# A program order built with DMA queues in its estimate, for a hybrid decoder layer

## The edit

The `w_in` weights, 40 blocks, lie in 24 slabs, three for each group of channels (two, two and one block), where they lay in 20 slabs of two blocks that neighbouring groups shared. In the model, a DMA starts when its queue and its data allow and lands after 2500 ns plus its bytes at 325 bytes a ns; each weight slab has a landing time, for which the generators wait. The stores and loads of the residual in the `w_o` step and the stores after the first FFN are put aside (`defer`) and issued in the program when the model has their data ready; a `w_o` group waits until its staging load should have landed. The other DMA calls give their size (`kb=`) in place of a time.

```diff
-            for s in range(20):
-                plan.append(("win", s, 2048))
+            for s in range(24):
+                plan.append(("win", s, 2048 if s % 3 < 2 else 1024))
...
+DMA_BPNS = 325.0
+DMA_LAT = 2500.0
...
-    def dma(self, queue, semkey, out_buf, in_buf, out_ap, in_ap, extra_reads=(), extra_writes=(), ns=None):
+    def dma(self, queue, semkey, out_buf, in_buf, out_ap, in_ap, extra_reads=(), extra_writes=(), kb=None):
         reads = _flat([in_buf] + list(extra_reads))
         writes = _flat([out_buf] + list(extra_writes))
         self._waits(queue, reads, writes)
         self.eng[queue].dma_start(out=out_ap, in_=in_ap).then_inc(self.sem[semkey], 16)
         self.cnt[semkey] += 16
         tok = (semkey, self.cnt[semkey])
-        if ns is not None:
-            start = max([0.0] + [b.tw for b in reads] + [max(b.tw, b.tr) for b in writes])
+        if kb is not None:
+            issue = max([self.t[queue]] + [b.tw for b in reads] + [max(b.tw, b.tr) for b in writes]) + 600.0
+            self.t[queue] = issue
+            land = self.transfer(issue, kb * 1024.0 / DMA_BPNS)
             for b in reads:
-                b.tr = max(b.tr, start + ns)
+                b.tr = max(b.tr, land)
             for b in writes:
-                b.tw = start + ns
+                b.tw = land
         self._record(tok, reads, writes)
         return tok
+
+    def transfer(self, issue, ns):
+        wait = 1.0
+        if self.dma_busy > self.t["pe"]:
+            wait = 2.0
+            self.dma_busy += ns
+        return issue + DMA_LAT + wait * ns
...
+    def w_land(self, key, commit):
+        tr = self.tr
+        n = self.n_land
+        kk = (key[1], key[2])
+        ne = PLAN[self.pidx[kk]][2]
+        issue = self.use_t[n - NSLOT + 1] if n >= NSLOT - 1 else 6000.0 + 600.0 * n
+        c = self.n_used.get(kk, 0)
+        nbytes = ne * 128.0 * (4.0, 6.0, 2.0)[min(c, 2)]
+        if not commit:
+            return max(tr.dma_busy, issue) + nbytes / DMA_BPNS + DMA_LAT
+        self.n_used[kk] = c + 1
+        self.use_t.append(tr.t["pe"] + MM_NS * ne / 128.0)
+        self.n_land += 1
+        tr.dma_busy = max(tr.dma_busy, issue) + nbytes / DMA_BPNS
+        return tr.dma_busy + DMA_LAT
+
+    def w_ready(self, tile, kind, idx):
+        key = (tile, kind, idx)
+        if key in self.w_buf:
+            return self.w_buf[key]
+        return self.w_land(key, False)
+
     def slab(self, tile, kind, idx):
+        key = (tile, kind, idx)
+        if key not in self.w_buf:
+            self.w_buf[key] = self.w_land(key, True)
+        b, ap = self.slab_at(tile, kind, idx)
+        b.tw = self.w_buf[key]
+        return b, ap
+
+    def slab_at(self, tile, kind, idx):
         key = (tile, kind, idx)
         if self.dry:
             if not self.reqs or self.reqs[-1] != key:
                 self.reqs.append(key)
-            return self.b_slot[0], self.slots[0]
+            return Buf(None), self.slots[0]
...
+    def defer(self, ready, fn):
+        self.dq.append((ready, self.dseq, fn))
+        self.dseq += 1
+        self.dq.sort(key=lambda x: x[:2])
+
+    def issue(self, until):
+        while self.dq and self.dq[0][0] <= until:
+            self.dq.pop(0)[2]()
...
             self.flush(tr.t["pe"])
+            self.issue(tr.t["pe"])
...
+                elif self.dq and self.dq[0][0] <= tr.t["dve"]:
+                    self.issue(tr.t["dve"])
...
-                yield ("f", lambda: tr.ready(u) if left[0] == 0 else INF)
+                yield ("f", lambda: max(tr.ready(u), self.w_ready(t, "gu%d" % which, f)) if left[0] == 0 else INF)
...
-                yield ("d", lambda: tr.ready(self.b_act))
+                yield ("d", lambda: max(tr.ready(self.b_act), self.w_ready(t, "dn%d" % which, 2 * d)))
...
-                    p = q % NH
-                    tr.dma(self.hq(), "pst%d" % (2 * p + d // 4) + self.hq(), self.b_hs[t][d - 3], h[d - 3], self.hs[t, :, d - 3:d + 1, :],
-                           self.hT[p][:, d - 3:d + 1, :], extra_reads=h[d - 2:d + 1],
-                           extra_writes=self.b_hs[t][d - 2:d + 1], ns=5000.0)
+                    self.defer(tr.ready([h[d]]), lambda d=d, q=q, t=t, h=h: self.store_h1(q, t, h, d))
...
+    def store_h1(self, q, t, h, d):
+        p = q % NH
+        self.tr.dma(self.hq(), "pst%d" % (2 * p + d // 4) + self.hq(), self.b_hs[t][d - 3], h[d - 3],
+                    self.hs[t, :, d - 3:d + 1, :], self.hT[p][:, d - 3:d + 1, :], extra_reads=h[d - 2:d + 1],
+                    extra_writes=self.b_hs[t][d - 2:d + 1], kb=1024)
+        if d == KC - 1:
+            self.f1_out.add(t)
+            self.stored[q] = self.tr.ready([], h)
...
-        sbuf, st = self.slab(tile, "win", c // 2)
-        ci = c % 2
+        sbuf, st = self.slab(tile, "win", 3 * (c // 5) + (c % 5) // 2)
+        ci = (c % 5) % 2
...
-            yield ("tail", lambda: tr.ready(u))
+            yield ("tail", lambda: self.w_ready(t, "win", 3 * j + 1))
...
-        S = {}
+        S = self.wo_stage
         for i in range(2):
             S[i] = self.stage_load(t, i, 1)
+
+        def put(i, hst, si):
+            self.stage_store(t, i, hst, si)
+            if i + 2 < KC:
+                self.defer(tr.ready([], [hst]), lambda: get(i + 2))
+            if i == KC - 1:
+                self.m_out.add(t)
+
+        def get(i):
+            S[i] = self.stage_load(t, i, 1)
         for i in range(KC):
-            yield ("wo", lambda: tr.ready(mm))
+            yield ("wo", lambda: max(tr.ready(mm), tr.ready([S[i][0]])) if i in S else INF)
             hst, si = S.pop(i)
             sbuf, st = self.slab(t, "wo", i // 2)
             ci = i % 2
@@ -1008,10 +1085,7 @@
             tr.op("dve", lambda E: E.scalar_tensor_tensor(
                 out=hst.ap, in0=ps.ap, scalar=0.5, in1=hst.ap, op0=ALU.mult, op1=ALU.add),
                 reads=[ps, hst], writes=[hst], cost=690)
-            self.stage_store(t, i, hst, si)
-            if i + 2 < KC:
-                S[i + 2] = self.stage_load(t, i + 2, 1)
-        self.m_out.add(t)
+            self.defer(tr.ready([hst]), lambda i=i, hst=hst, si=si: put(i, hst, si))
```

More of the change, by code:

```diff
@@ L83, in pack_weights @@
             w = inp["w_in"][0]
-            parts = [_kchunks(w, M1_SEQ[2 * idx + ci] * 128).reshape(128, -1) for ci in range(2)]
+            c0 = 5 * (idx // 3) + 2 * (idx % 3)
+            parts = [_kchunks(w, M1_SEQ[c0 + ci] * 128).reshape(128, -1) for ci in range(ne // 1024)]
             out[:, o:o + ne] = np.concatenate(parts, axis=1)
@@ L201, in __init__ @@
         self.fill = None
+        self.dma_busy = 0.0
         self.once = set()
@@ L448, in _program @@
         self.st_i = [0, 0]
+        self.w_buf = {}
+        self.n_land = 0
+        self.use_t = []
+        self.n_used = {}
+        self.dq = []
+        self.dseq = 0
         self.late = deque()
@@ L472, in _setup @@
         src = self.xT.rearrange("(k p) t -> p k t", p=128)
-        tr.dma("act", "misc", self.b_vecs, Buf(None), self.vecs[:], self.vecs_d[:], ns=3000.0)
+        tr.dma("act", "misc", self.b_vecs, Buf(None), self.vecs[:], self.vecs_d[:], kb=164)
         gates = []
@@ L476, in _setup @@
             gates.append(tr.dma("sp" if k % 2 == 0 else "act", "xc%d" % k, self.b_h[0][k], self.b_xsrc,
-                                self.hT[0][:, k, :], src[:, k, 0:T], ns=4000.0 + 800.0 * k))
+                                self.hT[0][:, k, :], src[:, k, 0:T], kb=256))
         self.x_gate = gates[4:]
@@ L495, in load_h @@
             tr.dma(self.hq(), "xld%d" % p + self.hq(), self.b_h[p][0], self.b_xsrc, self.hT[p][:, :, :], src,
-                   extra_writes=self.b_h[p][1:], ns=10000.0)
+                   extra_writes=self.b_h[p][1:], kb=2048)
         else:
             tr.dma(self.hq(), "xld%d" % p + self.hq(), self.b_h[p][0], self.b_hs[t][0], self.hT[p][:, :, :], self.hs[t],
-                   extra_reads=self.b_hs[t][1:], extra_writes=self.b_h[p][1:], ns=10000.0)
+                   extra_reads=self.b_hs[t][1:], extra_writes=self.b_h[p][1:], kb=2048)
     def stage_load(self, t, k, side):
@@ L505, in stage_load @@
         b.gen += 1
-        self.tr.dma(self.hq(), "sld%d" % i + self.hq(), b, self.b_hs[t][k], self.stage[i][:], self.hs[t, :, k, :], ns=3500.0)
+        self.tr.dma(self.hq(), "sld%d" % i + self.hq(), b, self.b_hs[t][k], self.stage[i][:], self.hs[t, :, k, :], kb=256)
         r = Ref(b, b.gen)
@@ L510, in stage_store @@
     def stage_store(self, t, k, r, i):
-        self.tr.dma(self.hq(), "sst%d" % i + self.hq(), self.b_hs[t][k], r, self.hs[t, :, k, :], self.stage[i][:], ns=3500.0)
+        self.tr.dma(self.hq(), "sst%d" % i + self.hq(), self.b_hs[t][k], r, self.hs[t, :, k, :], self.stage[i][:], kb=256)
     def write_back_first(self, kk):
         return False
-    def slab(self, tile, kind, idx):
+    def w_land(self, key, commit):
[18 more added lines that the diff above has]
+        return self.w_land(key, False)
```

(32 more changed lines are left out.)

## The program it belongs to

```python
D_MODEL = 1024; BATCH = 8; SEQ = 4096; D_FF = 2816; CONV_A = 31; CONV_B = 3
def swiglu(x, w_gate, w_up, w_down):
    return (jax.nn.silu(x @ w_gate) * (x @ w_up)) @ w_down

h = h + 0.5 * swiglu(rmsnorm(h, ffn1_norm), ffn1_w_gate, ffn1_w_up, ffn1_w_down)
u = rmsnorm(h, mix_norm)
a_val, a_gate, b_B, b_C, b_x, g_a, g_b = jnp.split(u @ w_in, SPLITS, axis=-1)   # 7 x 1024 columns
a = causal_depthwise_conv(a_val * jax.nn.sigmoid(a_gate), a_dw_w) + a_dw_b      # 31 taps
y_a = jax.nn.silu(layernorm(a, a_ln_g, a_ln_b)) @ a_w_out
y_b = (b_B * causal_depthwise_conv(b_C * b_x, b_conv_w)) @ b_w_out              # 3 taps
m = jax.nn.sigmoid(g_a) * y_a + jax.nn.sigmoid(g_b) * y_b
h = h + m @ w_o
h = h + 0.5 * swiglu(rmsnorm(h, ffn2_norm), ffn2_w_gate, ffn2_w_up, ffn2_w_down)
out = rmsnorm(h, final_norm)
```

## Baseline

| | |
|---|---|
| time, median of 3 runs | 3428.69 us (3423.88 to 3438.66) |
| the profiled execution's own time, its span | 3427.06 us, 3425.5 us |
| spans of the 8 cores | 3401.1 to 3425.5 us, granted TensorE clock 0.957 to 0.960 |
| TensorE matmul (PE) | 3075.6 us busy, 90% |
| TensorE weight loads (PEld) | 1374.1 us busy, x13952 |
| VectorE (DVE) | 2462.3 us, 72% |
| ScalarE (ACT), GpSimd (POOL) | 865.9 us, 25%; 251.1 us, 7% |
| DMA | 620.72 MB, mean 181 GB/s |

### Profiler output for the unedited kernel

How to read it: one execution, slowest core, us unless ns; L and a number is a source line. 1 busy time by engine, 2 the same in 40 slices (tenths; PEclk the granted TensorE clock), 3 DMA queues, 4 the chain that set the end, 5 groups by cost and what they waited for, 6 DMA issues and landing times.

```text
span 3425.5 us, 44533 instructions; the slowest of 8 cores (3401.1 to 3425.5 us)
## 1 busy us (share of the span) xinstructions
PE 3075.6 (90%) x13673; PEld 1374.1 (40%) x13952; DVE 2462.3 (72%) x3440; ACT 865.9 (25%) x1559; POOL 251.1 (7%) x461
## 2 busy tenths in 40 slices
PE   7978799889976998699997999879989999999977
PEld 3433344334432443244443444334434443444433
DVE  3257698778866887598886998768889378895232
ACT  2121223123311323123312232123222321322021
POOL 1111001101111000110001000000000000000000
PEclk9989899999998999899998999999999999999978
DMA  9999759969996577697556456564564655545542
GB/s 187 176 232 206 213 140 210 210 187 206 195 213 162 185 185 213 184 212 226 167 160 186 129 165 200 158 200 148 163 205 133 206 174 176 191 152 181 180 144 88
DMA packets 180262, 620.72 MB, mean 181 GB/s; under 512 B 20672, under 2 KB 20800, under 8 KB 176960
## 3 DMA queue, kind: packets, MB, share of 16 engines
q1 hardware_dynamic: 121312, 400.61, 37.5%
q0 software_dynamic: 58000, 216.04, 29.9%
q10 hardware_dynamic: 720, 1.22, 0.1%
HBM read 623.02 MB, written 105.91 MB: 213 GB/s over the span
## 4 chain that ended last, share of the span: by engine, by line
PE 66%; DMA 23%; DVE 4%; issue 4%; SPq 0%; ACT 0%; another core or an unknown queue 0%; POOL 0%; DVEq 0%; POOLq 0%; ACTq 0%
PE ps L396 66%; DMA hst<-hs 8%; DMA hs<-hst 5%; DMA wslot<-wpack 4%; DMA hT<-hs 2%; DVE acc L396 2%; DMA outT<-hT 1%; DMA hs<-hT 1%; DMA wbf<-wslot 1%; DMA hT<-xT 1%; DVE hT L396 1%; SPq L396 0%; DVE uM L396 0%; DVE rstdX L396 0%; DVE hst L396 0%
## 5 line engine op out<-in xcount | busy, mean ns | idle before, releaser
L396 DVE SCALAR_TENSOR_TENSOR acc<-abuf,vecs_sb,acc 128x512 f32<-128x512 f32 x1920 | 1434.3, 748 | 131.7 <-DVE acc L396 5.5
L396 PE MATMUL ps<-uF,wslot 128*128 128x512 bf16 x5518 | 1253.1, 383 | 65.6 <-DVE hst L396 19.8
L396 PE MATMUL ps<-uM,wslot 128*128 128x512 bf16 x3513 | 818.4, 388 | 85.0 <-DVE hst L396 34.4
L396 PEld LDWEIGHTS ps<-uF,wslot 128*128 128x128 bf16 x5632 | 553.6, 98 | 740.3 <-issue 90.2
L396 PE MATMUL ps<-act,wslot 128*128 128x512 bf16 x2760 | 628.9, 382 | 22.4 <-DMA wslot<-wpack 12.5
L396 PEld LDWEIGHTS ps<-uM,wslot 128*128 128x128 bf16 x3584 | 355.2, 100 | 528.1 <-issue 125.5
L396 ACT ACTIVATE fp<-ps 128x512 f32<-128x512 f32 x512 | 302.6, 595 | 999.9 <-PE ps L396 945.3
L396 DVE TENSOR_TENSOR act<-fp,ps 128x512 bf16<-128x512 f32 x352 | 238.5, 682 | 254.3 <-PE ps L396 225.2
L396 PEld LDWEIGHTS ps<-act,wslot 128*128 128x128 bf16 x2816 | 275.8, 98 | 359.1 <-issue 34.1
L396 ACT ACTIVATE sq<-hT 128x512 bf16<-128x512 f32 x252 | 156.0, 624 | 702.5 <-DVE hT L396 592.4
L396 PE MATMUL ps<-acc,wslot 128*128 128x512 bf16 x1007 | 241.6, 388 | 27.0 <-DVE hst L396 24.8
(11 more groups left out here) (42 smaller groups left out, 1073.9 us busy)
## 6 DMA issues: line engine op xcount, KB each, us to landing
wslot<-wbf SPq DMA_DIRECT2D x504, 512.0 KB, 4.2
wslot<-wpack POOLq DMA_DIRECT2D x168, 512.0 KB, 12.9
wslot<-wbf SPq DMA_DIRECT2D x192, 352.0 KB, 3.3
wbf<-wslot SPq DMA_DIRECT2D x84, 512.0 KB, 10.0
hst<-hs POOLq DMA_DIRECT2D x120, 256.0 KB, 5.0
wslot<-wpack POOLq DMA_DIRECT2D x64, 352.0 KB, 9.1
hs<-hst POOLq DMA_DIRECT2D x64, 256.0 KB, 3.9
hT<-hs POOLq DMA_DIRECT2D x8, 2048.0 KB, 11.0
```

What stands on the lines that cost most here:

```text
L396: ins = getattr(E, meth)(*a, **kw)
```

## On the chip

The kernel now needs 3.2% less time.

The kernel after takes 3329.18 us, median of 4 runs, beside 3426.28 us for the kernel before on the same chip; the ratio is 0.9684, 95% interval 0.9596 to 0.9772. At that ratio 108 us are saved, 78 to 138 by its interval. The profiled execution took 3302.81 us, with a span of 3301.1 us, and its cores were granted a clock of 0.968 to 0.972 (before 0.957 to 0.960).

What follows compares the result with a forecast made beforehand. The prediction took TensorE, with 13,952 weight loads, to bound the kernel; savings of 75 + 38 = 113 us on its path gave 3429 - 113 = 3316 us, 8 times in 10 between 3220 and 3410 us.

Steps and rivals of the forecast that it cites:

- TensorE's waits for the residual add of the w_o step: TensorE's 84.0 us of waits for the w_o step on the residual tile, expected nearly gone, 75 us saved.
- its waits for ScalarE's squares: TensorE's 113.4 us of waits for squares, with VectorE held by residual loads behind them; a third, 38 us, saved.
- no longer block the GpSimd queue: Claim that loads and stores of the w_o step would stop blocking GpSimd's queue; no size of its own.
- The slower end that was feared: w_o spread to 5 us a group holds accumulator slots, 25 us longer per tile: about 3495 us; slower by over 0.5%, 0.12.
- nearly 5 us a group: Pace of w_o groups through two staging buffers before: load, add, store of 5.0 + 0.7 + 3.9 us.
- The first 300 us: Opening stretch, DMA engines busy 0.99 of the time, about 48 us lost; the same bytes must still come.
- The 3180 us taken for TensorE's best: Whole kernel's 13,952 weight loads at the good stretches' 1316 in 300 us; some 248 us less than now.
- the 200 us left over: Loss remaining outside the first 300 us, said to agree with TensorE's two waits of 113.4 and 84.0 us.

## Looking back

### Why the prediction was right

It forecast 3316 us, faster, by 113 us: 75 from TensorE's waits for the residual add of the w_o step, and 38, a third, from its waits for ScalarE's squares. At the measured ratio of 0.9684, 108 us were saved (78 to 138 by its interval). The direction and the main cause held, and the first of the two terms; the second did not, and that the sum still came out so near is in part luck, since other waits fell in its place.

- **The main cause is the w_o step.** Before, its eight groups of a tile were put in the program at once, though two staging buffers set their pace, so TensorE and VectorE, which take their programs in order, stood behind adds whose residual had not landed. With that part of the change alone on the kernel before, the kernel takes 0.9686 of its time (3335 us), about as much as the whole change gives (0.9684, and 0.9622 when measured again, with an interval of 0.9517 to 0.9726); with all of the change but that part, 0.9975, and TensorE waits 88.3 us for the add, as before (84.0). After the change it waits 12.3 us: 71.7 us saved of the 75 forecast.

- **How it acts: work in between, and not a faster w_o.** From the first add of a tile to its eighth it took 47.0 us before and 53.6 us after, on average over the tiles. What changed is that TensorE has FFN matmuls between the groups, two groups and then 48 others. With only the gate, one changed line that lets a group wait for its load in the model, the wait for the add fell to 22.6 us, though VectorE stood as long for residual loads as before (196.2 + 93.6 us against 190.0 + 109.6); the runs took 3361 and 3375 us. Stores and loads issued when the model has their data ready, on top of it, with the same programs on all engines but GpSimd, shortened VectorE's waits to 217 to 253 us in sum on the four cores of one die and the runs to 3335 us. That they "no longer block the GpSimd queue", as the prediction has it, was too strong: after the change that queue still stood 477.9 us for the adds whose results it stores (524.3 before).

- **The slower end that was feared rested on a wrong premise.** It had the w_o step spread from 1.8 to 5 us a group and holding the accumulators 25 us longer per tile. But 47.0 us from the first to the eighth add is 6.7 us a group: the step was slower than that already, and only the matmuls were early. The sum of a load, an add and a store, shared by two buffers, nearly 5 us a group, was too small. After the change the step did grow, by 6.6 us a tile, and TensorE's wait for the add fell all the same.

- **The step that failed: a third of the 113.4 us of waits for ScalarE's squares.** The prediction put VectorE, held up by residual loads, behind them, and expected better estimates to take 38 us off. They rose to 144.5 us. In the trace only 44.1 of the 113.4 us had VectorE behind ScalarE's square; 51.6 us stood behind the loads of the tile on which the FFN works (`hT`), which the prediction did not look at. After the change VectorE's part is 4.4 us, and that of these loads 110.3 us, with one wait of 35.7 us at the last tile. With the w_o part alone the squares take 96.5 us (101.4 on that core before), with no wait over 13.1 us; with all but the w_o part 107.9 us, of which 83.4 us behind these loads. So most of the growth comes with the rest of the change, and the wait at the last tile only with both together; which piece of the rest does it, the runs do not show.

- **What took the place of this term.** TensorE waited 5.8 us for cast weights where it had waited 32.3, 17.9 us for the FFN's activations where it had waited 29.3, and less for some of VectorE's tiles. Its waits in all fell by 313.5 - 210.9 = 102.6 us. The span fell by 124.4. The other 21.8 us agree with a granted clock that rose from 0.957 to 0.970: in the trace 258 weight loads came about 0.43 us ahead of the next before, and 161 after, where most are 0.22 us apart, and 97 x 0.21 us is about 20 us.

- **The first 300 us** were rightly left out of the sum: 1104 weight loads before, 1059 after, with the DMA engines busy for 0.98 of the time.

- **The 3180 us taken for TensorE's best**, at the rate of 1316 weight loads in 300 us, were not its best: the kernel after has a stretch with 1391. So it was chance that the 200 us left over agreed with two waits of 113.4 and 84.0 us; all of TensorE's waits came to 313.5 us. The sum did not rest on it, as the waits gave the size.

- **The other parts are small.** Without the weights' landing times the kernel after takes 3346 us, 0.9721, with 26.0 us of waits for cast weights against 5.8. With the 20 shared slabs of w_in it took 3297 us in a single run, so the new slabs are not the cause of the gain.

### What to carry to other kernels

When a program order is built by a model, the work that waits for a transfer must wait for it in the model too; a group that is put in early because its matmul inputs are there holds up everything behind it on two engines that take their programs in order. Here one line that gates it got roughly half to two thirds of the gain (0.9791, beside 0.9622 for the whole change on the same chip and 0.9686 for the w_o part on another). To size such a change, take the bottleneck engine's own wait for that step, not the idle time of the engine that it waits behind: with the gate alone VectorE's waits for residual loads stayed at 196.2 + 93.6 us, and the kernel was some 2% faster. And follow such a wait one step further back before a share of it is put on a cause: of the waits for the squares, less than half had VectorE behind them.

### What the runs showed of the hardware

**A short wait cost TensorE more than its own length.** In the kernel before it stood 6.08 us for a square, until 1086.42 us. From 1086.81 us on ten weight loads, one a matmul, came 0.43 us apart, where those ahead of the wait had come 0.22 us apart. A second wait followed, 2.00 us for cast weights; then some came 0.22 us apart, from 1094.99 us on again 0.43, and from 1097.97 us on 0.22 (timeline of PEld: start, busy, instruction, count, idle before):

```profile
1087.23 0.15 PEld L396 LDWEIGHTS ps<-act,wslot 128*128 128x128 bf16 x1 [0.28 <-issue]
...
1093.49 1.21 PEld L396 LDWEIGHTS ps<-act,wslot 128*128 128x128 bf16 x7 [2.70 <-issue]
...
1097.97 2.08 PEld L396 LDWEIGHTS ps<-uF,wslot 128*128 128x128 bf16 x10 [0.28 <-issue]
```

The granted clock of these stretches (the number behind the five engines) was 0.50, the level of 1.2 GHz, then 0.93, mostly that of 2.4 GHz, and 0.50 again:

```profile
1086.00:1091.00 5.00, 4.58 (x11) 1.68 (x12) 4.57 (x8) 1.50 (x3) 0.66 (x2) 0.50 1.01 300
1091.00:1095.00 4.00, 2.00 (x9) 0.64 (x8) 1.25 (x2) 0.00 (x0) 0.00 (x0) 0.93 0.16 24
1095.00:1098.00 3.00, 2.78 (x8) 1.04 (x8) 0.56 (x1) 0.00 (x0) 0.00 (x0) 0.50 0.00 0
```

With 16 matmuls 0.21 us longer each, the two waits cost an estimated 3.4 us on top of their own 8.1 us.

The Trainium skill, "TensorE: Matmul & The Clock Gate", section "Loop structure matters more than you think", says that a long wait for a DMA between matmuls drops the clock to half; the trace agrees, here with a wait that began at VectorE.

**On GpSimd's queue, a transfer that waited for its data held up those behind it.** At the last tile of the kernel after, GpSimd's queue held two output stores ahead of the residual's (timeline of POOL and DVE: start, us, instruction, idle before and its releaser):

```profile
3113.13 0.63 DVE L409 SCALAR_TENSOR_TENSOR hst<-ps,hst 128x512 f32<-128x512 f32 x1
...
3118.26 0.77 POOL L409 DMA_DIRECT2D outT<-hT  x1 [8.67 <-DVE hT L409]
3123.61 0.76 POOL L409 DMA_DIRECT2D outT<-hT  x1 [4.58 <-DMA outT<-hT]
3124.36 0.56 POOL L409 DMA_DIRECT2D hst<-hs  x1
3124.91 0.56 POOL L409 DMA_DIRECT2D hs<-hst  x1
3130.99 0.69 DVE L409 SCALAR_TENSOR_TENSOR hst<-ps,hst 128x512 f32<-128x512 f32 x1 [11.93 <-DMA hst<-hs]
```

The add at 3113.13 us was over at 3113.76, and its store was issued at 3124.91, behind the second output store, which waited for the first to land. The load ahead of it, issued at 3124.36, could have gone at 3112.57, when the store out of its buffer landed. VectorE then stood 11.93 us for this load, and this is part of TensorE's longest wait, 35.7 us, in which no FFN work was left. The Trainium skill, "DMA: Bandwidth & Descriptors", section "Anatomy of one DMA — SWDGE (gpsimd) path", says that a wait for a semaphore is spent on the issuing sequencer, before the transfer is handed over; the trace agrees. A queue of its own for the output was not tried.
